# Seven of the first 24 adaLN units summed by VectorE instead of TensorE's strip products

## The edit

Units 10 to 14 (in the passes v, vc and o), 17 (second of vh) and 19 (second of x1) are no longer given to TensorE's strip products or ScalarE's copy. VectorE multiplies each of the eight inner blocks by its column of silu(c), adding them up in the ninth block, and the column products then sum over the partitions with a column of ones. The diff shows where the sums stand among VectorE's instructions. The weights and the order of their loads and releases stay.

```diff
--- before.py
+++ after.py
@@ -168,7 +168,15 @@
 IN1_UNIT = {"q": 0, "k": 1, "kc": 1, "v": 2, "vc": 2, "o": 3, "vh": 4, "x1": 5, "x2": 6, "fn": 7}
 ROWS = ("v", "vc", "o")
 ADA_UNITS = [("ada0", u) for u in range(NA)] + [("ada1", u) for u in range(NA)]
+SUMMED = (10, 11, 12, 13, 14, 17, 19)
 MERGE_ORDER = (2, 1, 0)
+
+
+def strips_before(i):
+
+    return sum(j not in SUMMED for j in range(i))
+
+
 QUAD = 4608
 
 
@@ -626,7 +634,7 @@
             def ada(a, u, bank):
 
 
-                pe.wait_ge(sem("ada_sum"), u + 1)
+                pe.wait_ge(sem("ada_sum"), len(SUMMED) + u + 1)
                 s = PLAN[f"ada{a}"][0][u][0]
                 for m in range(4):
                     o = 4 * u + m
@@ -645,10 +653,12 @@
 
             def strip_rows(i):
 
+                if i in SUMMED:
+                    return
                 name, u = ADA_UNITS[i]
                 s, _, n = PLAN[name][0][u]
                 if i:
-                    pe.wait_ge(sem("strip_in"), i)
+                    pe.wait_ge(sem("strip_in"), strips_before(i))
                 pe.wait_ge(quad_full[s], DMA3 * n)
                 for r in range(2):
                     for g in range(4):
@@ -661,7 +671,10 @@
 
                 name, u = ADA_UNITS[i]
                 s = PLAN[name][0][u][0]
-                pe.wait_ge(sem("strip_in"), i + 1)
+                if i in SUMMED:
+                    pe.wait_ge(sem("ada_sum"), SUMMED.index(i) + 1)
+                else:
+                    pe.wait_ge(sem("strip_in"), strips_before(i) + 1)
                 if i == 4:
                     pe.wait_ge(sem("mod_in"), 1)
                 for m in range(4):
@@ -671,8 +684,8 @@
                         o, v_, n = 32 + 4 * (u - 4) + m, 0, 1
                     else:
                         o, v_, n = 64 + 4 * u + m, 2, 1
-                    last = mm(ps[:, 3, o:o + n], quads[:, s, 4096 + m * P:4096 + (m + 1) * P], const("strips")[:, v_:v_ + n],
-                              start=True, stop=True)
+                    w = const("ones")[:, 0:1] if i in SUMMED else const("strips")[:, v_:v_ + n]
+                    last = mm(ps[:, 3, o:o + n], quads[:, s, 4096 + m * P:4096 + (m + 1) * P], w, start=True, stop=True)
                 last.then_inc(used, 1)
 
             def filter_rows(b, o, bank):
@@ -1520,9 +1533,11 @@
 
             def strip_in(i):
 
+                if i in SUMMED:
+                    return
                 name, u = ADA_UNITS[i]
                 s = PLAN[name][0][u][0]
-                act.wait_ge(sem("strip_mm"), i + 1)
+                act.wait_ge(sem("strip_mm"), strips_before(i) + 1)
                 ac(quads[:, s, 4096:4608], ps[:, 2, :], ACT.Copy).then_inc(sem("strip_in"), 1)
 
             std = st[:, 2:4]
@@ -1879,14 +1894,15 @@
                 fence()
                 return v.tensor_scalar(r, r, PI, -PI, ALU.min, ALU.max)
 
-            def ada_sum(a, u):
-
-                s, _, n = PLAN[f"ada{a}"][0][u]
-                dve.wait_ge(full[s], DMA3 * n)
-                c = 0 if a == 0 else 16
-                acc = ring[:, s, 4096:4608]
+            def ada_sum(name, u):
+
+                s, _, n = PLAN[name][0][u]
+                of, ready = (ring, full) if name == "ada2" else (quads, quad_full)
+                dve.wait_ge(ready[s], DMA3 * n)
+                c = 0 if name == "ada0" else 16
+                acc = of[:, s, 4096:4608]
                 for k in range(KD):
-                    w = ring[:, s, k * 512:(k + 1) * 512]
+                    w = of[:, s, k * 512:(k + 1) * 512]
                     if k == 0:
                         last = v.tensor_scalar(acc, w, cact[:, c:c + 1], None, ALU.mult)
                     else:
@@ -2063,15 +2079,20 @@
                     v.scalar_tensor_tensor(acc[:, h, o], kc[:, h, i], col("mcw", tap * 8 + 4 + h), acc[:, h, o], ALU.mult, ALU.add)
                 fence()
             v.tensor_copy(kc, acc).then_inc(sem("conv_qk"), 1)
+            ada_sum(*ADA_UNITS[10])
             dve.wait_ge(sem("rows_in"), 16 * N_ROWS_IN)
             v_in("v", 0)
+            ada_sum(*ADA_UNITS[11])
             v_in("v", 1)
+            ada_sum(*ADA_UNITS[12])
             dve.wait_ge(sem("function_done"), 1)
             v.reciprocal(kn[:, :], kn[:, :])
             v_in("vc", 0)
             dve.wait_ge(sem("function_done"), 2)
             v.tensor_scalar(z[:, ZQ:ZQ + 4, :], z[:, ZQ:ZQ + 4, :], float(P) ** -0.5, None, ALU.mult).then_inc(sem("ml_ready"), 1)
+            ada_sum(*ADA_UNITS[13])
             v_in("vc", 1)
+            ada_sum(*ADA_UNITS[14])
             dve.wait_ge(sem("gate_rows_mm"), 1)
             v.tensor_copy(gate_in, ps[:, 4, :]).then_inc(sem("ml_ready"), 1)
 
@@ -2159,6 +2180,8 @@
                     weight_args(j + 1)
                 if j:
                     head_out(j - 1)
+                if j in (0, 2):
+                    ada_sum(*ADA_UNITS[19 if j else 17])
                 if j in (3, 5, 7):
                     fence()
                     conv_hy(j - 3, j - 2, (j + 11) // 2)
@@ -2783,16 +2806,16 @@
                 last.then_inc(sem("y_rows"), 1)
 
                 if l == 0:
-                    ada_sum(2, 0)
+                    ada_sum("ada2", 0)
                 out_add(f"out2_{l}", 2 + 2 * l, 7 + 4 * l)
                 norm_columns(5 + 2 * l, hT, ga[:, 8:16], mod[:, 24:32])
                 if l == 0:
                     for c in range(NCH):
                         chunk_act(2 * c + 2)
                         if c < NCH - 1:
-                            ada_sum(2, c + 1)
+                            ada_sum("ada2", c + 1)
                         if c == NCH - 2:
-                            ada_sum(2, NA - 1)
+                            ada_sum("ada2", NA - 1)
                     mod_in(2, 0, NA, 2)
                     ada_first(2, "ga1")
                     ada_rest(2, "gf1")
```

## The program it belongs to

```python
mod_l = jnp.split((jax.nn.silu(c) @ ada_w[l] + ada_b[l])[:, None, :], 6, axis=-1)
mod_c = jnp.split((jax.nn.silu(c_ctx) @ ada_w[l] + ada_b[l])[None, None, :], 6, axis=-1)
zc = modulate(rmsnorm(ctx, norm1_w[l]), mod_c[0], mod_c[1]) @ w_in[l] + b_in[l]
zl = modulate(rmsnorm(x, norm1_w[l]), mod_l[0], mod_l[1]) @ w_in[l] + b_in[l]
...
x = x + mod_l[2] * token_mixer_out(zl, lat_grid, lp, ml_l)
x = x + mod_l[5] * hier_moe(modulate(rmsnorm(x, norm2_w[l]), mod_l[3], mod_l[4]), lp)
```

## Baseline

| | |
|---|---|
| median of 3 runs | 2076.23 us (2067.12 to 2077.78) |
| the profiled execution's own time | 2075.38 us |
| its span | 2073.5 us |
| busy over the span: PE, DVE, ACT | 1929.7, 625.1, 299.3 us |
| window 110 to 145 us: PE, DVE, ACT busy | 35.00, 8.21, 6.04 us |
| window 145 to 200 us: PE, DVE, ACT busy | 55.00, 13.68, 13.88 us |
| window 200 to 252 us: PE, DVE, ACT busy | 51.72, 21.17, 9.41 us |
| window 252 to 310 us: PE, DVE, ACT busy | 56.19, 43.46, 13.55 us |
| DMA's mean busy share in these four windows | 0.61, 0.59, 0.69, 0.66 |

### Its profile

The page is one execution under the profiler, slowest core; times in us unless marked ns, Lnnn a source line. Parts: engine busy times, 40 slices in busy tenths (PEclk is TensorE's granted clock), DMA queues, the critical chain, the costliest instruction groups (busy, mean ns, idle before and its releaser), DMA issues.

```text
span 2073.5 us, 46067 instructions
## 1 busy us (share of the span) xinstructions
PE 1929.7 (93%) x20906; PEld 1317.5 (64%) x20906; DVE 625.1 (30%) x1562; ACT 299.3 (14%) x675; POOL 15.4 (1%) x25
## 2 busy tenths in 40 slices
PE   5899999998899798899997997799999999999997
PEld 2654778884698356477675555466666666666665
DVE  3623474532222455322323453301101111111032
ACT  2312121002111224100001133101000000100001
POOL 1000000000000000000000000000000000000000
PEclk9999999999899898799998997899999999999998
DMA  9856663226797422267675240499999999999994
GB/s 364 279 205 247 242 223 116 88 105 207 245 345 281 163 97 82 103 212 252 205 258 188 100 144 15 171 364 391 400 390 400 386 393 395 385 403 389 385 390 187
DMA packets 225612, 528.58 MB, mean 255 GB/s; under 512 B 14960, under 2 KB 72656, under 8 KB 225088
## 3 DMA queue, kind: packets, MB, share of 16 engines
q1 hardware_dynamic: 221168, 509.17, 66.6%
q0 software_dynamic: 1984, 8.79, 1.2%
q10 hardware_dynamic: 2256, 7.56, 1.0%
HBM read 520.49 MB, written 4.98 MB: 253 GB/s over the span
## 4 chain that ended last, share of the span: by engine, by line
PE 86%; DVE 7%; SPq 2%; ACT 2%; DMA 2%; issue 1%; DVEq 1%; ACTq 0%
PE ps L1151 26%; PE ps L1163 13%; PE ps L1107 8%; PE ps L1322 7%; PE ps L780 5%; PE ps L1089 4%; PE ps L973 4%; PE ps L1174 2%; DVE ring L1894 2%; PE ps L776 2%; PE ps L988 2%; SPq L466 2%; PE ps L656 2%; DMA ring<-in_ada_w 1%; PE ps L1369 1%
## 5 line engine op out<-in xcount | busy, mean ns | idle before, releaser
L1151 PE MATMUL ps<-ring,arena 128*32 128x256 f32 (+1 forms) x10752 | 550.4, 365 | 6.4 <-issue 3.4
L1151 PEld LDWEIGHTS ps<-ring,arena 128*32 128x32 f32 x10752 | 374.1, 110 | 174.8 <-issue 7.5
L1163 PE MATMUL ps<-ring,arena 128*32 128x256 f32 x4992 | 276.6, 381 | 2.9 <-DVE arena L2504 2.9
L1163 PEld LDWEIGHTS ps<-ring,arena 128*32 128x32 f32 x4992 | 179.8, 110 | 93.7 <-issue 4.6
L1107 PE MATMUL ps<-hT,ring 128*128 128x256 f32 x704 | 158.6, 387 | 9.7 <-DMA ring<-in_w_ff_down 9.7
L1322 PE MATMUL ps<-ring,hT 128*128 128x512 f32 (+1 forms) x384 | 153.1, 552 | 0.9 <-DVE hT L1923 0.9
L1107 PEld LDWEIGHTS ps<-hT,ring 128*128 128x128 f32 x704 | 135.8, 194 | 28.5 <-DMA ring<-in_w_ff_down 9.8
L2490 DVE TENSOR_TENSOR arena<-arena,ps 128x256 f32<-128x256 f32 (+1 forms) x72 | 27.0, 375 | 405.3 <-ACT arena L1705 405.3
L1322 PEld LDWEIGHTS ps<-ring,hT 128*128 128x128 f32 x384 | 70.3, 191 | 69.9 <-issue 69.4
L780 PE MATMUL ps<-hT,ring 128*128 128x256 f32 x384 | 90.0, 388 | 2.1 <-DVE hT L1923 2.1
L1705 ACT ACTIVATE arena<-ps 128x256 f32<-128x256 f32 (+1 forms) x84 | 24.9, 370 | 456.1 <-PE ps L1151 456.1
(11 more groups left out here) (386 smaller groups left out, 1642.4 us busy)
## 6 DMA issues: line engine op xcount, KB each, us to landing
ring<-in_w_exp_down SPq DMA_DIRECT2D x176, 512.0 KB, 7.1
ring<-in_w_exp_gate SPq DMA_DIRECT2D x128, 512.0 KB, 5.4
ring<-in_w_exp_up SPq DMA_DIRECT2D x128, 512.0 KB, 7.5
ring<-in_w_ada SPq DMA_DIRECT2D x48, 768.0 KB, 6.1
ring<-in_w_in SPq DMA_DIRECT2D x36, 768.0 KB, 7.3
ring<-in_w_exp_gate SPq DMA_DIRECT2D x64, 384.0 KB, 7.4
ring<-in_w_exp_up SPq DMA_DIRECT2D x64, 384.0 KB, 9.3
ring<-in_ada_w SPq DMA_DIRECT2D x24, 768.0 KB, 9.3
```

Source lines behind the costliest of these rows:

```text
L1151: last = mm(ps[32 * q:32 * q + 32, base + t_, j * n:(j + 1) * n], src[:, k, 32 * t_:32 * t_ + 32], w[:, q], start=k == 0 and j == 0, stop= ...
L1163: last = mm(ps[32 * q:32 * q + 32, bank + t_ // 2, (t_ % 2) * 256:(t_ % 2 + 1) * 256], rows[:, t_, o:o + 32], cells[:, cell, r * D + q * 2 ...
```

## A guess before measuring

The prediction took TensorE to set the time from 130 to 310 us, with VectorE often idle. Strips saved 13.0 us, less two waits of 1.4, gave 10.2: 2076.2 - 10.2 = 2066.0 us, range 2059 to 2072.

## Timing with the edit

The edit hardly moved the run time (-0.41%).

The changed kernel takes 2063.19 us (median of 20 runs, 2056.5 to 2073.69) against 2071.27 us for the kernel before, measured beside it (20 runs, 2065.66 to 2078.79). The ratio is 0.9959, 95% interval 0.9948 to 0.997: 8 us less, between 6 and 11. The profiled execution took 2061.8 us, its span is 2060.0 us.

What follows compares the result with a forecast made beforehand.

Steps and rivals of the forecast that it cites:

- What one removed strip is worth: TensorE's chain: seven sets of strip products of 1.85 us each removed, 13.0 us; each unit's four column products stay.
- 1.4 us for unit 10's column products: Unit 10: VectorE's sum ends near 139.0, the piece before at 137.6, so the column products wait about 1.4 us.
- 1.4 us for the gate products: Unit 14: sum to 176.7, then gate rows copied; gate products could start at 176.0 but wait till 177.4.
- The sum of unit 10: Added VectorE sum, estimated at 6.2 us from seven 751 ns operations; starts after the convolution at 132.8, ends near 139.0.
- 13.0 - 1.4 - 1.4 = 10.2: Total saving in us: seven strips' time less the waits at units 10 and 14, giving 2066.0 us.
- The head passes: Units 17 and 19: sum delays the head's product by 2 us, within about 5 us of slack; both strips saved whole.

## Review

### Why the time came out inside the range, and where the sum was wrong

**The main cause.** The kernel became faster because TensorE, which bounds these passes, no longer makes strip products of five of the seven units, while VectorE sums them in time that was idle. With those five alone (11, 12, 13, 17, 19) the kernel took 2064.57 us against 2073.08, ratio 0.9956; with the other two alone (10, 14) 2072.58 us, ratio 1.0; with all seven 2063.19 against 2071.27, ratio 0.9959.

**What one removed strip is worth.** Foreseen were 1.85 us each, 13.0 for seven. In the passes v and vc (units 10 to 13) it was 2.04 us, since the two pieces that it had parted now run through in 6.87 us instead of 3.43 + 3.63. Unit 14's strip stood between a piece and the gate products, where nothing joins up, and gave 1.85. In the head passes it was 1.86 (101.09 to 97.37 us for two). Together 4 x 2.04 + 1.85 + 3.7 = 13.7 us, so this term was 0.7 too small.

**Where VectorE comes late.** Both waits were named and nearly sized: 1.4 us for unit 10's column products, measured 1.59; 1.4 us for the gate products, measured 1.62, of which the load of unit 14's weights, which held up its sum, made 0.31. The sum of unit 10 took 6.3 us (138.22 to 144.49), where 6.2 had been estimated. Unforeseen was some 0.3 us more before the gates' columns. Waits in all: about 3.5 us instead of 2.8.

**The step that failed: "13.0 - 1.4 - 1.4 = 10.2".** This sum took the strips' own time less two waits, and so priced a wait at its own length. Behind the 1.6 us wait for unit 10 TensorE's granted clock fell to 0.50, and the next products took 1.33 us instead of 0.79 and 4.95 instead of 3.54: 1.95 us more, above the wait itself. A second fall, over the head scores and the piece after them, cost 3.00 - 1.92 and 4.06 - 3.45, 1.7 us. With 0.1 us on the gate products that is 3.7 us, which the sum had left out: 13.7 - 3.5 - 3.7 = 6.5, and the stretch from v to the first piece of vh and the head passes behind it gave 2.8 + 3.7 = 6.5 us in both traces.

**That the lower clock behind unit 10 comes from the wait** is shown from two sides. It was there in all three traces with the wait (two of the changed kernel, one with units 10 and 14 alone) and, at this place, in none of the five without it. And with useless strip products put where TensorE would wait, and VectorE's sums unchanged, the wait and the fall both vanished, and the stretch from v to the first piece of vh took 70.77 us instead of 73.58. That VectorE's reading slows the matmuls is ruled out: with units 10 and 14 alone VectorE was idle (busy 0.00) while the same products ran at a clock of 0.51. What else it takes beside the wait is open: eight one-column products stood right behind it, and products of 512 columns behind the other 1.6 us wait, after which the clock stayed at 1.00. The Trainium skill, "TensorE: Matmul & The Clock Gate", section "What's actually happening", says that a gate passes half or all of the clock pulses, 1.2 or 2.4 GHz, by how busy TensorE has been recently; the traces agree, with 0.50 and 1.00 and a fall right behind the wait. The second fall is less clear: one trace of the kernel before has it too, behind narrow products and a wait of 0.3 us. It appeared in both traces of the changed kernel, in one of three of the kernel before, and not with five sums, two sums or useless strips in the waits, although the same narrow products and the wait of 0.3 us stand there in all of them. That the change brings it about is not shown.

**The head passes** went as foreseen. The sum of unit 17 stood between two steps of VectorE whose starts moved from 5.47 to 7.76 us apart, 2.3 us where 2 had been foreseen; this had slack, and both strips were saved whole (3.7 us).

**The whole time.** Predicted were 10.2 us less than 2076.2, 2066.0 us; measured are 8.1 less than 2071.27, 2063.19. That the two times are only 2.8 us apart is partly luck, since the kernel before itself measured 5 us lower in the later runs. That the time lies in the range of 2059 to 2072 says little of the mechanism: the kernel before, at 2071.27, lies in it too. The interval of 6 to 11 us covers the 6.5 us that the two touched stretches gave; in a second comparison, with five runs of the changed kernel, the saving was 10.7 us with an interval of 8 to 14, which does not.

**What stays open.** The part behind the head passes, where nothing changed, took 1753.1 and 1755.4 us in the changed kernel's traces, 1758.0 to 1765.6 in three of the kernel before, 1758.8 with units 10 and 14 alone, 1763.4 with five sums and 1763.0 with the waits filled. The difference goes with the clock: from the end of the head passes to 1600 us it was 0.50 for 109 and 119 us in the changed kernel's traces, and for 126 to 140 us in the other six. Chance moves that part by at least 7.6 us within one kernel, and the traced executions are not the middle ones (the changed kernel's second trace is of the fastest of its five runs). Whether the change also shortens it by a few us, by shifting what follows, eight traces can't tell. It would explain why five sums, 3.3 us shorter than seven in the touched stretches, measured no faster as a whole (2064.57 and 2062.43 us in the same comparison), but chance would as well.

### What to carry to other kernels

Work moved off a bounding TensorE pays by its own time plus what joins up where it stood (here 1.85 + 0.19 us), but in full only where the other engine is done before TensorE asks. Check each moved unit against the moment at which it is wanted, and leave out those that come late: two of the seven here together paid nothing. A short wait in a dense run of matmuls can cost more than twice its length, because the matmuls behind it may run at the lower clock.

### What the runs showed of the hardware

A wait of 1.6 us in an otherwise dense run of matmuls was followed by a granted clock of 0.50 in three traces of three; the wait of 1.6 us before the gate products, in the same kernel, was followed by no fall at once (the next piece took 3.70 us on TensorE's timeline, as in the kernel before). The cost of a wait thus depends on more than its length. Nor does a fall need a wait: in two of eight traces a piece right behind sixteen one-column products, with no idling before it, took 5.39 us instead of 3.70, and in three of eight a fall came behind products of 64 and 4 rows with 0.3 us of idling.

One multiply-add of VectorE over 128x512 float32 with a scalar per partition took 751 ns, the last one of a sum ending 6.27 us after the first began. The Trainium skill, "VectorE: DVE Perf Modes", in its section on the TRN2 errata, gives 691 ns for a float32 `tensor_tensor` of 512 elements; the `tensor_tensor` operations of that size here took 0.69 us and agree, and the form with the scalar took 60 ns more.
